# Attention output projection, moved from the end of each head pair into the attention loop, token tile by token tile

## The chip, the cores and the metric

The kernel runs on all 8 cores of one Trainium2 chip, each core with one batch element and no exchange between cores. The metric is device time in microseconds of the slowest core.

## The reference

One inference step of a two-layer encoder, width 1024, for a prompt of 2048 tokens and a sample of 16 tokens per batch element. Layer by layer:

```python
x = x + 0.5 * swiglu(rmsnorm(x), ...)      # ffn 0
x = x + even_mixer(rmsnorm(x), ...)        # layer 0: short conv and forgetting attention
x = x + 0.5 * swiglu(rmsnorm(x), ...)      # ffn 1
...                                        # layer 1: ffn 2, odd_mixer, ffn 3, final norm
```

The change lies in the attention of `even_mixer`, 8 heads of 64:

```python
s = einsum(q, k) * 64 ** -0.5 + c_q - c_k  # c: running sum of the log forget gates
s = where(k_pos <= q_pos, s, -inf)
yb = einsum(softmax(s), v)                 # the sample attends to 2048 cached keys and 16 new ones
y = concatenate([ya, yb]) @ w_out          # added to x
```

## The kernel before, in words

**Layout.** The residual stream `xT` stays on chip, transposed: 8 chunks of 128 channels (`DC`) by 2064 tokens. Tokens are cut in five tiles, `TT`: four prompt tiles of 512 (0 to 3) and the sample tile of 16 (number 4). The normalised input of the next layer is `xn`, in the same layout.

**Who orders the work.** The program is written out in full by Python. `p.op(engine, ...)` (L162) appends an instruction to that engine's list, and each engine executes its list in that order; a resource table (`Res`, `_add`, L96) derives the semaphore waits from what an instruction reads and writes. PSUM banks are exclusive resources. All matmuls go through the helper `mm` (L463), so the profile puts them on L464. Weights come through a queue on POOL (`WQ`).

**Attention** (L886 to L936) runs over four pairs of heads, `pr`. For a pair it computes Q and K of all five tiles (L894 to L910), stores K, and builds a list of groups. A group is one head and one tile of queries. Before the change the order is head 0: tiles 0, 1, 2, 3, sample; then head 1 likewise. Prompt tile Q has 4Q + 4 key blocks of 128, the last four of them diagonal and shorter; the sample group has 16 cached blocks and one new one, with 16 queries each.

`attn_run` (L835) turns the groups into steps, one for each key block. A step is: scores matmul into bank 2 or 3 (`emit_qk`, L841), exponential on ScalarE (L869), value matmul and a ones-matmul for the softmax sums (L871, L872). The scores of the next step are written ahead of the rest of the present one:

```python
emit_qk(0)
for si in range(len(steps)):
    if si + 1 < len(steps):
        emit_qk(si + 1)
    emit_rest(si)
```

At the last step of a group VectorE takes the reciprocal of the sums (L875) and writes the product to `ybT` (L877), the pair's attention output. Output banks alternate between groups (4, 5 and 6, 7).

**Projection.** When all ten groups of a pair are written, `project` (L603) multiplies `ybT` with the pair's 128 rows of the output weight: 8 chunks x 5 tiles, one matmul each, in two alternating banks, and VectorE adds each result to `xT` (L615). For pairs 0 to 2 the chunk is the outer loop. In the last pair the tile is the outer loop, and `tail_tiles` (L510) puts the next layer's norm of the tile before behind each tile: `norm_tile` (L481) squares on ScalarE (L487), eight ones-matmuls, logarithm and exponential on ScalarE (L491, L493), eight products on VectorE (L498). Its scratch for squares, `em_sq8`, lies on the pair's buffer for the cached K and V.

Of the kernel before, what the change touches and what calls it, by code (L numbers as in the profile page):

```python
# [10 lines left out]
ALU = mybir.AluOpType  # L11
# [3 lines left out]
DC = 8  # L15
SEQ = 2048
NS = 16
# [4 lines left out]
TT = [(0, 512), (512, 512), (1024, 512), (1536, 512), (2048, 16)]  # L22
# [281 lines left out]
def build_nc(stages=None):  # L304
# [39 lines left out]
    p = Prog()  # L344
    MARKS.clear()
    st = ExitStack()
    with st:
# [3 lines left out]
        xT = sb("xT", [128, DC, NT], F32)  # L351
        r_xT = [[p.res(f"xT{c}_{t}") for t in range(5)] for c in range(DC)]
# [16 lines left out]
        PS = [st.enter_context(nc.psum_tensor(f"ps{i}", [128, 512], F32)) for i in range(8)]  # L369
        r_ps = [p.res(f"ps{i}", excl=True) for i in range(8)]  # L370
# [55 lines left out]
        for t, (t0, n) in enumerate(TT):  # L426
            for c in range(DC):
# [8 lines left out]
              writes=[r_wstf])  # L436
# [20 lines left out]
        for g in range(8):  # L457
            p.op("dve", lambda e, g=g: e.tensor_tensor(out=wstm[:, g, :], in0=wst_f[:, g * 128:(g + 1) * 128],
                                                       in1=tri_f[:], op=ALU.mult),
# [3 lines left out]
        def mm(out, lhsT, rhs, start, stop, reads, writes):  # L463
            p.op("pe", lambda e: e.matmul(out, lhsT=lhsT, rhs=rhs, start=start, stop=stop, skip_group_check=True),  # L464
                 reads=reads, writes=writes)
# [162 lines left out]
        def even_mixer(nxt):  # L628
# [195 lines left out]
            r_ck = p.res("ck")  # L824
            k_ck = r_ck
            ybT = cv.bf16(NT)
            r_yb = p.res("yb")
            kst, r_kst = vst, r_vst
            pT = [cv.bf16(512) for _ in range(2)]
            r_pT = [p.res(f"pT{b}") for b in range(2)]  # L830
# [1 line left out]
            pcnt = [0]  # L832
            scnt = [0]

            def attn_run(groups):  # L835
                steps = []
                for gi, (hh, q0, nq, ktiles) in enumerate(groups):
                    for idx, kt in enumerate(ktiles):
                        steps.append((gi, idx, len(ktiles), hh, q0, nq, kt))

                def emit_qk(si):  # L841
                    gi, idx, nkt, hh, q0, nq, (kt_ap, v_ap, b_ap, nk, n0, rr) = steps[si]
                    rows = slice(hh * 64, hh * 64 + 64)
                    sb_ = 2 + (si % 2)
                    sps = PS[sb_]
                    diag = n0 is not None
                    n0_ = n0 if diag else 0
                    N = nq - n0_
                    dn = min(128, N) if diag else 0
                    QH = Qz[hh]  # L850
                    if diag:
                        mm(sps[:nk, 0:dn], ident_b[:nk, :nk], maskneg[:nk, 0:dn], True, False, [r_const], [r_ps[sb_]])
                        mm(sps[:nk, 0:dn], kt_ap, QH[:, q0 + n0_:q0 + n0_ + dn], False, True, [r_qk] + rr, [r_ps[sb_]])
                        if N > dn:
                            mm(sps[:nk, dn:N], kt_ap, QH[:, q0 + n0_ + dn:q0 + nq], True, True, [r_qk] + rr, [r_ps[sb_]])
                    else:
                        mm(sps[:nk, 0:N], kt_ap, QH[:, q0:q0 + nq], True, True, [r_qk] + rr, [r_ps[sb_]])

                def emit_rest(si):
                    gi, idx, nkt, hh, q0, nq, (kt_ap, v_ap, b_ap, nk, n0, rr) = steps[si]  # L860
                    rows = slice(hh * 64, hh * 64 + 64)
                    sb_ = 2 + (si % 2)
                    sps = PS[sb_]
                    obank = 4 + 2 * (gi % 2)
                    ops_, lps_ = PS[obank], PS[obank + 1]
                    n0_ = n0 if n0 is not None else 0
                    N = nq - n0_
                    pb_ = si % 2
                    p.op("act", lambda e: e.activation(out=pT[pb_][:nk, 0:N], in_=sps[:nk, 0:N], func=AF.Exp, bias=b_ap, scale=0.125),  # L869
                         reads=[r_ps[sb_], r_bias], writes=[r_pT[pb_]])  # L870
                    mm(ops_[:, n0_:nq], v_ap, pT[pb_][:nk, 0:N], idx == 0, idx == nkt - 1, [r_pT[pb_], r_V] + rr, [r_ps[obank]])  # L871
                    mm(lps_[:, n0_:nq], ones_b[:nk, :], pT[pb_][:nk, 0:N], idx == 0, idx == nkt - 1, [r_pT[pb_], r_const],  # L872
                       [r_ps[obank + 1]])
                    if idx == nkt - 1:
                        p.op("dve", lambda e: e.reciprocal(out=rl[rows, 0:nq], in_=lps_[rows, 0:nq]),  # L875
                             reads=[r_ps[obank + 1]], writes=[r_rl])
                        p.op("dve", lambda e: e.tensor_tensor(out=ybT[rows, q0:q0 + nq], in0=ops_[rows, 0:nq], in1=rl[rows, 0:nq], op=ALU.mult),  # L877
                             reads=[r_ps[obank], r_rl], writes=[r_yb])

                emit_qk(0)  # L880
                for si in range(len(steps)):
# [4 lines that stand above are left out]
            for pr in range(4):  # L886
                itA = wq.next()
                itO = wq.next()
                wA = itA.ap.rearrange("p (m c j) -> p m c j", m=2, c=DC)
                p.dma("pool", lambda e, pr=pr: e.dma_start(out=cKT[:, :], in_=ckt_in[pr * 128:(pr + 1) * 128, :]), k_ck,  # L890
                      writes=[r_ck])
                p.dma("pool", lambda e, pr=pr: e.dma_start(
                    out=cVb.rearrange("p j n -> p (j n)"), in_=cv_in[pr]), k_ck, writes=[r_ck])
                for t, (t0, n) in enumerate(TT):  # L894
                    b = t % 2
                    pq, pk = PS[b], PS[6 + b]
                    for c in range(DC):
                        mm(pq[:, :n], wA[:, 0, c, :], xn[:, c, t0:t0 + n], c == 0, c == DC - 1, [itA.res, r_xn[c][t]], [r_ps[b]])
                    for c in range(DC):
                        mm(pk[:, :n], wA[:, 1, c, :], xn[:, c, t0:t0 + n], c == 0, c == DC - 1, [itA.res, r_xn[c][t]], [r_ps[6 + b]])  # L900
                    p.op("act", lambda e, n=n, t0=t0, pq=pq: e.activation(out=Qz[0][0:64, t0:t0 + n], in_=pq[0:64, :n], func=AF.Copy),
                         reads=[r_ps[b]], writes=[r_qk])
                    p.op("act", lambda e, n=n, t0=t0, pq=pq: e.activation(out=Qz[1][64:128, t0:t0 + n], in_=pq[64:128, :n], func=AF.Copy),
                         reads=[r_ps[b]], writes=[r_qk])
                    p.op("act", lambda e, n=n, t0=t0, pk=pk: e.activation(out=KT[:, t0:t0 + n], in_=pk[:, :n], func=AF.Copy),
                         reads=[r_ps[6 + b]], writes=[r_qk])
                    p.op("dve", lambda e, n=n, b=b, pk=pk: e.tensor_copy(out=kst[b][:, :n], in_=pk[:, :n]),
                         reads=[r_ps[6 + b]], writes=[r_kst[b]])
                    p.dma("sp", lambda e, n=n, b=b, t0=t0, pr=pr: e.dma_start(
                        out=kT_o[pr * 128:(pr + 1) * 128, t0:t0 + n], in_=kst[b][:, :n]), r_kst[b], reads=[r_kst[b]])  # L910
                wq.release(itA)
                groups = []
                for hh in range(2):
                    h = 2 * pr + hh
                    rows = slice(hh * 64, hh * 64 + 64)
                    for Q in range(4):
                        kts = []
                        for j in range(4 * Q + 4):
                            n0 = (j - 4 * Q) * 128 if j >= 4 * Q else None
                            bi = bidx[(Q, j)]  # L920
                            kts.append((KT[:, j * 128:(j + 1) * 128], Vb[:, j, pr * 128:(pr + 1) * 128],
                                        biasP[:, bi * 8 + h:bi * 8 + h + 1], 128, n0, []))
                        groups.append((hh, Q * 512, 512, kts))
                    kts = []
                    for j in range(16):
                        kts.append((cKT[:, j * 128:(j + 1) * 128], cVb[:, j, :], biasS[:, j * 8 + h:j * 8 + h + 1],
                                    128, None, [r_ck]))
                    kts.append((KT[:, SEQ:NT], Vb[0:16, 16, pr * 128:(pr + 1) * 128],
                                biasS[0:16, 128 + h:128 + h + 1], 16, 0, []))
                    groups.append((hh, SEQ, NS, kts))  # L930
                attn_run(groups)
                if pr == 3:
                    set_sq8(em_sq8)
                project([itO], [ybT[:, :]], [r_yb], bank0=(4 if pr == 3 else 6), nxt=(nxt if pr == 3 else None))
                wq.release(itO)
            p.barrier()  # L936

# [354 lines left out]
```

How the kernel before makes its waits and increments, by code:

```python
        def run(e, eng):  # L196
            for o in streams[e]:
                for name, val in o.waits.items():
                    if isinstance(name, DmaKey):
                        eng.wait_ge(name.sem, 16 * val)
                    else:
                        eng.wait_ge(esem[name], streams[name][val - 1].inc_count)
                ins = o.fn(eng)
                if o.is_dma:
                    ins.then_inc(o.key.sem, 16)
                elif o.need_inc:
                    ins.then_inc(esem[e], 1)
            if e == "sp":
                for s, v in final:
                    eng.wait_ge(s, v)
```

## Time and profile before

| | us |
|---|---|
| median of two runs | 3771.53 (3718.85 and 3824.21) |
| the profiled execution, whole | 3725.07 |
| span of its slowest core, first to last instruction | 3723.3 |
| TensorE matmuls busy | 3114.6 (84%) |
| VectorE busy | 1381.1 (37%) |
| ScalarE busy | 865.8 (23%) |

All times of instructions below are microseconds from the start of the slowest core's span. The attention of this kernel lies between about 909 and 1449. PE is TensorE's matmuls, PEld its weight loads, DVE VectorE, ACT ScalarE, POOL GpSimd, SP SyncE. PEclk is the granted TensorE clock as a share of 2.4 GHz: 0.5 is 1.2 GHz. Matmuls are pipelined, so their busy time overlaps and includes latency. In a timeline row, "x2" are two instructions merged, and the bracket gives the idle time before and what ended it.

### The profile page before, as it was taken

To read this page: it belongs to the slowest core of one execution; us is meant where nothing else is said; L and a number is where in the kernel's file an instruction comes from. 1 tells how busy PE (TensorE), PEld (TensorE's weight loads), DVE (VectorE), ACT (ScalarE), POOL (GpSimd) and SP (SyncE) were. 2 spreads that over 40 slices of the span, in tenths; PEclk is the share of its full clock that TensorE was granted. 3 is DMA by queue.
4 is the path that set the end of the run, shared out by engine and by line. 5 is a ranking of instruction groups with operands and counts; after the bars stand their busy time and mean duration, and the time that the engine had idled before them with its cause. 6 is when DMAs were issued, how large, how long until landed. Compare 5 with 4: busy or idle time off the path is not lost.

```text
span 3723.3 us, 46448 instructions; the slowest of 8 cores (3694.1 to 3723.3 us)
## 1 busy us (share of the span) xinstructions
PE 3114.6 (84%) x16014; PEld 1396.6 (38%) x16014; DVE 1381.1 (37%) x2356; ACT 865.8 (23%) x1675; POOL 125.9 (3%) x247
## 2 busy tenths in 40 slices
PE   2999997876777777999998999987897875999996
PEld 0444443334332332444443444432453332444442
DVE  2333325443444444333333333335322025333325
ACT  2111112001554462111122111125201534111112
POOL 0000000000000000000000000000000000000000
PEclk9999997787887797999998999998669987999997
DMA  4322120331001001212121211202001000222112
GB/s 127 52 35 35 23 40 6 40 72 33 12 18 29 18 12 23 35 35 35 18 45 29 35 35 31 37 10 43 18 0 25 1 0 1 52 35 35 23 23 92
DMA packets 55155, 118.04 MB, mean 32 GB/s; under 512 B 12273, under 2 KB 14705, under 8 KB 54930
## 3 DMA queue, kind: packets, MB, share of 16 engines
q0 software_dynamic: 33408, 88.11, 14.5%
q1 hardware_dynamic: 21522, 26.96, 2.3%
q8 instruction: 137, 2.24, 0.3%
q14 instruction: 88, 0.72, 0.1%
HBM read 186.01 MB, written 17.14 MB: 55 GB/s over the span
## 4 chain that ended last, share of the span: by engine, by line
PE 74%; DVE 8%; ACT 7%; issue 6%; DMA 3%; SPq 1%; DVEq 0%; ACTq 0%; POOL 0%; POOLq 0%
PE ps L464 74%; ACT arena L869 3%; DVE arena L498 2%; DVE xT L615 2%; DVE xT L579 2%; ACT arena L1102 1%; SPq L428 1%; DMA arena<-ssc 1%; DMA vv<-arena 1%; ACT arena L491 0%; ACT arena L493 0%; DMA yT<-arena 0%; DVEq L202 0%; ACT L970 0%; DMA poolA<-owa 0%
## 5 line engine op out<-in xcount | busy, mean ns | idle before, releaser
L464 PE MATMUL ps<-arena,poolA 128*128 128x512 bf16 (+1 forms) x8320 | 1530.4, 343 | 62.2 <-ACT arena L970 27.6
L464 PE MATMUL ps<-arena,poolB 128*128 128x512 bf16 (+1 forms) x4160 | 891.1, 351 | 274.2 <-DVE xT L579 148.1
L464 PEld LDWEIGHTS ps<-arena,poolA 128*128 128x128 bf16 x8320 | 704.2, 99 | 886.2 <-issue 161.4
L464 PEld LDWEIGHTS ps<-arena,poolB 128*128 128x128 bf16 x4160 | 337.7, 99 | 823.8 <-issue 571.2
L564 DVE TENSOR_TENSOR arena<-ps,arena 128x512 bf16<-128x512 f32 (+1 forms) x440 | 258.8, 588 | 982.6 <-PE ps L464 977.8
L562 ACT ACTIVATE arena<-ps 128x512 bf16<-128x512 f32 (+1 forms) x440 | 226.1, 515 | 1608.7 <-PE ps L464 1608.7
L579 DVE SCALAR_TENSOR_TENSOR xT<-ps,xT 128x512 f32<-128x512 f32 (+1 forms) x800 | 457.0, 586 | 336.5 <-PE ps L464 336.2
L464 PE MATMUL ps<-arena 128*128 128x512 bf16 (+4 forms) x1628 | 341.4, 308 | 112.4 <-ACT arena L869 75.6
L464 PE MATMUL ps<-arena,ones_b 128*128 128x512 bf16 (+3 forms) x736 | 218.9, 343 | 84.5 <-ACT arena L487 83.7
L464 PEld LDWEIGHTS ps<-arena 128*128 128x128 bf16 x1628 | 141.0, 98 | 290.1 <-issue 194.8
L869 ACT ACTIVATE arena<-ps,arena 128x512 bf16<-128x512 f32 (+5 forms) x456 | 225.5, 518 | 101.6 <-PE ps L464 98.6
L464 PE MATMUL ps<-arena,ones_f 1*128 1x128 f32 (+4 forms) x414 | 160.2, 495 | 44.7 <-ACT arena L1142 36.9
L615 DVE TENSOR_TENSOR xT<-ps,xT 128x512 f32<-128x512 f32 (+1 forms) x280 | 154.3, 584 | 80.5 <-PE ps L464 80.4
L875 DVE RECIPROCAL arena<-ps 64x512 f32<-64x512 f32 (+1 forms) x40 | 109.4, 2735 | 193.0 <-PE ps L464 192.8
L498 DVE SCALAR_TENSOR_TENSOR arena<-xT,pv_sb,arena 128x512 bf16<-128x512 f32 (+1 forms) x240 | 136.9, 643 | 88.1 <-ACT arena L493 63.8
L487 ACT ACTIVATE arena<-xT 128x512 bf16<-128x512 f32 (+1 forms) x280 | 130.3, 533 | 41.2 <-DVE xT L579 31.1
L395 POOL DMA_DIRECT2D poolA<-wgu x88 | 46.7, 531 | 2654.4 <-PE ps L464 2654.2
L464 PEld LDWEIGHTS ps<-arena,ones_f 1*128 1x128 f32 (+1 forms) x414 | 100.7, 296 | 81.3 <-issue 65.9
L464 PEld LDWEIGHTS ps<-arena,ones_b 128*128 128x128 bf16 x736 | 75.3, 102 | 136.1 <-issue 117.9
L464 PE MATMUL ps<-poolB,arena 128*128 128x512 bf16 (+3 forms) x408 | 71.2, 324 | 11.6 <-DVE arena L741 11.2
L491 ACT ACTIVATE arena<-ps 128x512 f32<-128x512 f32 (+1 forms) x35 | 18.0, 515 | 246.4 <-PE ps L464 222.0
L1147 DVE TENSOR_TENSOR arena<-arena 128x512 f32<-128x512 f32 (+1 forms) x5 | 2.9, 589 | 169.2 <-ACT arena L1145 169.2
(103 smaller groups left out, 786.7 us busy)
## 6 DMA issues: line engine op xcount, KB each, us to landing
poolA<-wgu POOLq DMA_DIRECT2D x88, 512.0 KB, 5.3
poolB<-wd POOLq DMA_DIRECT2D x88, 256.0 KB, 9.1
xT<-xT_in SPq DMA_DIRECT2D x32, 256.0 KB, 13.8
yT<-arena SPq DMA_DIRECT2D x32, 256.0 KB, 2.1
poolA<-ewa POOLq DMA_DIRECT2D x10, 512.0 KB, 8.5
vv<-arena SPq DMA_DIRECT2D x16, 256.0 KB, 2.8
kT<-arena SPq DMA_DIRECT2D x16, 256.0 KB, 2.1
poolA<-owa POOLq DMA_DIRECT2D x6, 512.0 KB, 10.7
```

What stands on the lines that cost most here:

```text
L395: return lambda e, ap: e.dma_start(out=ap, in_=src)
L428: p.dma("sp", lambda e, c=c, t0=t0, n=n: e.dma_start(out=xT[:, c, t0:t0 + n], in_=x_in[c * 128:(c + 1) * 128, t0:t0 + n]), r_xT[c][t], wri ...
L464: p.op("pe", lambda e: e.matmul(out, lhsT=lhsT, rhs=rhs, start=start, stop=stop, skip_group_check=True), reads=reads, writes=writes)
L487: p.op("act", lambda e, c=c: e.activation(out=sq8[:, c, :n], in_=xT[:, c, t0:t0 + n], func=AF.Square), reads=[r_xT[c][t]], writes=[r_sq8[c]])
L498: p.op("dve", lambda e, c=c, gs=gs: e.scalar_tensor_tensor(out=xn[:, c, t0:t0 + n], in0=xT[:, c, t0:t0 + n], scalar=gs, in1=rstd[:, :n], o ...
L562: p.op("act", lambda e, b=b, n=n, gps=gps: e.activation(out=sg[b][:, :n], in_=gps[:, :n], func=AF.Silu), reads=[r_ps[b]], writes=[r_sg[b]])
L564: p.op("dve", lambda e, b=b, n=n, t0=t0, ups=ups: e.tensor_tensor(out=hT[hb][:, fl, t0:t0 + n], in0=ups[:, :n], in1=sg[b][:, :n], op=ALU.m ...
L579: p.op("dve", lambda e: e.scalar_tensor_tensor(out=xT[:, c, t0:t0 + n], in0=yps[:, :n], scalar=0.5, in1=xT[:, c, t0:t0 + n], op0=ALU.mult, ...
L615: p.op("dve", lambda e: e.tensor_tensor(out=xT[:, c, t0:t0 + n], in0=yps[:, :n], in1=xT[:, c, t0:t0 + n], op=ALU.add), reads=[r_ps[b], r_x ...
L869: p.op("act", lambda e: e.activation(out=pT[pb_][:nk, 0:N], in_=sps[:nk, 0:N], func=AF.Exp, bias=b_ap, scale=0.125), reads=[r_ps[sb_], r_b ...
L875: p.op("dve", lambda e: e.reciprocal(out=rl[rows, 0:nq], in_=lps_[rows, 0:nq]), reads=[r_ps[obank + 1]], writes=[r_rl])
L1102: p.op("act", lambda e, db=db, j=j, cc=cc: e.activation(out=dg[db][:, j, :], in_=ident_f[:], func=AF.Copy, scale=pv[:, PV_DW + j * 4 + cc: ...
```

## The change

Groups are built by `prompt_group` and `sample_group` and ordered by tile: both heads' sample groups, then both heads of tile 0, of tile 1, 2 and 3. When the second head of a tile has been written, `attn_run` calls `tile_done`, which writes that tile's projection, `proj_tile`: eight matmuls of one chunk each, and eight additions. Pairs 0 to 2 alternate between banks 0 and 1, the last pair uses bank 0 alone and leaves bank 1 to the norm. In the last pair `proj_tile` also writes the norm of the tile finished before it; the norm of tile 3 follows at the end. `ybT` has five resources, one for each tile. `project` is no longer called for the attention.

```diff
-            r_yb = p.res("yb")
+            r_ybt = [p.res(f"yb{t}") for t in range(5)]
...
-            def attn_run(groups):
+            def attn_run(groups, tile_done):
...
                         p.op("dve", ... ybT[rows, q0:q0 + nq] ...,
-                             reads=[r_ps[obank], r_rl], writes=[r_yb])
+                             reads=[r_ps[obank], r_rl], writes=[r_ybt[min(q0 // 512, 4)]])
+                        if gi in tile_done:
+                            tile_done[gi]()
...
-                groups = []
-                for hh in range(2):
...
-                attn_run(groups)
-                if pr == 3:
-                    set_sq8(em_sq8)
-                project([itO], [ybT[:, :]], [r_yb], bank0=(4 if pr == 3 else 6), nxt=(nxt if pr == 3 else None))
+                groups = [sample_group(0), sample_group(1)]
+                tiles_order = [4]
+                for Q in range(4):
+                    groups += [prompt_group(0, Q), prompt_group(1, Q)]
+                    tiles_order.append(Q)
+                last = pr == 3
+                if last:
+                    set_sq8(em_sq8)
+                prev = [None]
+
+                def proj_tile(t, itO=itO, last=last):
+                    t0, n = TT[t]
+                    for c in range(DC):
+                        b = 0 if last else (c % 2)
+                        mm(PS[b][:, :n], itO.ap[:, c * 128:(c + 1) * 128], ybT[:, t0:t0 + n], True, True, [itO.res, r_ybt[t]], [r_ps[b]])
+                        p.op("dve", ... xT[:, c, t0:t0 + n] = PS[b][:, :n] + xT[:, c, t0:t0 + n] ...,
+                             reads=[r_ps[b], r_xT[c][t]], writes=[r_xT[c][t]])
+                    if last:
+                        if prev[0] is not None:
+                            norm_tile(prev[0], nxt[0], ssb=1, final=nxt[1])
+                        prev[0] = t
+
+                tile_done = {2 * i + 1: (lambda t=t: proj_tile(t)) for i, t in enumerate(tiles_order)}
+                attn_run(groups, tile_done)
+                if last:
+                    norm_tile(prev[0], nxt[0], ssb=1, final=nxt[1])
                 wq.release(itO)
```

## Rows read from the trace of the kernel before

**Rows 1.** The chain that ended last, shares of the span by engine and line.

```profile
PE ps L464 74%; ACT arena L869 3%; DVE arena L498 2%; DVE xT L615 2%; DVE xT L579 2%; ACT arena L1102 1%; SPq L428 1%; DMA arena<-ssc 1%; DMA vv<-arena 1%; ACT arena L491 0%; ACT arena L493 0%; DMA yT<-arena 0%; DVEq L202 0%; ACT L970 0%; DMA poolA<-owa 0%
```

**Rows 2.** Busy time by window, pair 1's attention and projection: PE, PEld, DVE, ACT, POOL, PEclk, DMA.

```profile
1047.00:1131.50 84.50, 62.86 (x405) 29.42 (x401) 34.08 (x22) 57.52 (x118) 1.05 (x2) 0.91 0.06 10
1131.50:1161.00 29.50, 19.41 (x42) 4.37 (x43) 21.26 (x40) 0.00 (x0) 0.53 (x1) 0.50 0.21 36
```

**Rows 3.** Timeline at the end of pair 1, to the next pair's first matmul.

```profile
1130.63 0.17 PE L464 MATMUL ps<-arena,ones_b 16*128 16x16 bf16 x1
...
1131.27 0.18 DVE L877 TENSOR_TENSOR arena<-ps,arena 64x16 bf16<-64x16 f32 x1
...
1131.60 1.01 PE L464 MATMUL ps<-arena,poolB 128*128 128x512 bf16 x2 [0.80 <-DVE arena L877]
1132.29 1.29 DVE L615 TENSOR_TENSOR xT<-ps,xT 128x512 f32<-128x512 f32 x2 [0.84 <-PE ps L464]
...
1133.12 1.18 PE L464 MATMUL ps<-arena,poolB 128*128 128x512 bf16 x2 [0.52 <-DVE xT L615]
...
1160.38 0.59 PE L464 MATMUL ps<-arena,poolA 128*128 128x512 bf16 x1
```

**Rows 4.** Timeline at the end of a prompt group inside pair 1's attention.

```profile
1068.52 0.22 PE L464 MATMUL ps<-arena,ones_b 128*128 128x128 bf16 x1
...
1068.58 0.38 PE L464 MATMUL ps<-arena 128*128 128x512 bf16 x1
...
1068.85 3.35 DVE L875 RECIPROCAL arena<-ps 64x512 f32<-64x512 f32 x1 [5.97 <-PE ps L464]
...
1069.66 0.38 PE L464 MATMUL ps<-arena 128*128 128x512 bf16 x1 [0.71 <-ACT arena L869]
...
1072.30 0.68 DVE L877 TENSOR_TENSOR arena<-ps,arena 64x512 bf16<-64x512 f32 x1
```

**Rows 5.** Timeline, ScalarE, full steps of attention at the full clock.

```profile
1102.21 1.33 ACT L869 ACTIVATE arena<-ps,arena 128x512 bf16<-128x512 f32 x2 [0.58 <-PE ps L464]
...
1103.95 1.33 ACT L869 ACTIVATE arena<-ps,arena 128x512 bf16<-128x512 f32 x2 [0.40 <-PE ps L464]
```

**Rows 6.** Timeline of the last pair's projection and norms, up to the next layer.

```profile
1388.61 0.17 PE L464 MATMUL ps<-arena,ones_b 16*128 16x16 bf16 x1
...
1401.26 2.42 PE L464 MATMUL ps<-arena,ones_b 128*128 128x512 bf16 x8
...
1403.77 0.60 ACT L491 ACTIVATE arena<-ps 128x512 f32<-128x512 f32 x1 [6.91 <-PE ps L464]
...
1405.00 4.25 ACT L487 ACTIVATE arena<-xT 128x512 bf16<-128x512 f32 x8
1405.19 5.39 DVE L498 SCALAR_TENSOR_TENSOR arena<-xT,pv_sb,arena 128x512 bf16<-128x512 f32 x8 [2.93 <-ACT arena L493]
...
1441.48 0.33 PE L464 MATMUL ps<-arena,poolB 128*128 128x16 bf16 x2 [0.27 <-DVE xT L615]
...
1442.08 0.33 PE L464 MATMUL ps<-arena,poolB 128*128 128x16 bf16 x2 [0.27 <-DVE xT L615]
...
1442.36 3.57 PE L464 MATMUL ps<-arena,ones_b 128*128 128x512 bf16 x8
...
1448.63 16.53 PE L464 MATMUL ps<-arena,poolA 128*128 128x512 bf16 x71
```

**Rows 7.** Busy time by window: three restarts of dense matmuls, then two idle stretches.

```profile
1031.90:1037.90 6.00, 6.00 (x25) 2.55 (x25) 1.10 (x3) 1.78 (x3) 0.00 (x0) 0.85 0.02 4
1088.40:1096.40 8.00, 6.98 (x31) 2.92 (x32) 3.28 (x3) 4.53 (x9) 0.00 (x0) 0.58 0.00 0
1348.30:1354.30 6.00, 4.97 (x22) 2.18 (x23) 2.76 (x1) 3.52 (x7) 0.00 (x0) 0.76 0.01 3
583.40:589.70 6.30, 0.00 (x0) 0.01 (x1) 6.12 (x10) 4.22 (x9) 0.00 (x0) 0.75 0.00 1
1404.20:1411.30 7.10, 0.00 (x0) 0.00 (x0) 6.11 (x10) 4.96 (x10) 0.00 (x0) 0.85 0.00 0
```

More of the change, by code:

```diff
@@ L911, in even_mixer, with prompt_group, sample_group @@
                 wq.release(itA)
-                groups = []
-                for hh in range(2):
+                def prompt_group(hh, Q):
                     h = 2 * pr + hh
[L915 to L923, printed above, removed]
+                    kts = []
+                    for j in range(4 * Q + 4):
+                        n0 = (j - 4 * Q) * 128 if j >= 4 * Q else None
+                        bi = bidx[(Q, j)]
+                        kts.append((KT[:, j * 128:(j + 1) * 128], Vb[:, j, pr * 128:(pr + 1) * 128],
+                                    biasP[:, bi * 8 + h:bi * 8 + h + 1], 128, n0, []))
+                    return (hh, Q * 512, 512, kts)
+                def sample_group(hh):
+                    h = 2 * pr + hh
                     kts = []
@@ L929, in even_mixer @@
                                 biasS[0:16, 128 + h:128 + h + 1], 16, 0, []))
-                    groups.append((hh, SEQ, NS, kts))
-                attn_run(groups)
-                if pr == 3:
-                    set_sq8(em_sq8)
-                project([itO], [ybT[:, :]], [r_yb], bank0=(4 if pr == 3 else 6), nxt=(nxt if pr == 3 else None))
+                    return (hh, SEQ, NS, kts)
+                groups = [sample_group(0), sample_group(1)]
[5 more added lines that the diff above has]
+                if last:
+                    set_sq8(em_sq8)
+                prev = [None]
[4 more added lines that the diff above has]
+                        mm(PS[b][:, :n], itO.ap[:, c * 128:(c + 1) * 128], ybT[:, t0:t0 + n], True, True, [itO.res, r_ybt[t]], [r_ps[b]])
+                        p.op("dve", lambda e, c=c, b=b: e.tensor_tensor(out=xT[:, c, t0:t0 + n], in0=PS[b][:, :n], in1=xT[:, c, t0:t0 + n], op=ALU.add),
+                             reads=[r_ps[b], r_xT[c][t]], writes=[r_xT[c][t]])
[7 more added lines that the diff above has]
+                    norm_tile(prev[0], nxt[0], ssb=1, final=nxt[1])
                 wq.release(itO)
```

## The prediction

> **What bounds the kernel now.** I read the chain of waits first. Its summary [rows 1] puts 74% of the span on TensorE, all of it recorded at L464, the line of the helper `mm`. So what an edit costs is what it does to TensorE's order of work. Then the busy time by stage [rows 2]: a pair's attention takes about 84 us at a granted clock of 0.91, the 29.5 us of projection behind it run at 0.50, with TensorE's busy time inflated by latency and VectorE busy for 21.3 us. The projection is neither TensorE's nor VectorE's throughput but a loop between the two. The timeline shows that loop [rows 3]: a matmul into a bank starts at 1131.60, the addition that empties it at 1132.29, the next matmul into the same bank at 1133.12. That is 0.69 + 0.83, 1.53 us for a bank (1.52 by the rounded rows), and with two banks two chunks every 1.53 us. From the last softmax-sum matmul (1130.63) to the first matmul of the next pair (1160.38) a pair pays 29.75 us; in the last pair the same stretch, with the norms, runs from 1388.61 to 1448.63, 60.0 us [rows 6]. These are what the change can save. Last I looked at the end of a prompt group inside attention [rows 4]: VectorE begins the reciprocal at 1068.85 and needs 3.35 us for it, the product starts at 1072.30, and TensorE does not care: it goes on at 1068.58 with the next group.
>
> **The change, part by part.** TensorE executes matmuls in the order written. `attn_run` writes the scores of step si+1, then the value and sum matmuls of step si, then (new) the projection of the tile. Behind the last sum matmul of a tile nothing stands ahead of the projection, and the projection needs `ybT`, which the reciprocal and the product still have to make.
>
> 1. The added wait, once for each prompt tile. From the start of the last sum matmul: 0.33 to the reciprocal, 3.45 to the product's start, 0.68 for it [rows 4], 0.15 to the matmul (1131.27 + 0.18 to 1131.60 [rows 3]), 4.61; the old next matmul came 0.06 later [rows 4], so 4.55 us are new. Queued behind it on TensorE are the scores of step si+2, the value matmul of si+1, and through them all of ScalarE's exponentials. In the old kernel the only such wait was the sample group's, 0.97 us (1130.63 to 1131.60), because its reciprocal is 16 wide. That one stays.
>
> 2. The projection of a prompt tile, pairs 0 to 2: eight chunks on banks 0 and 1. Three loops of 1.53, then 0.59 to the eighth matmul (the offset inside a group of two: 1.18 less 0.59), and 0.42 for it: 5.60 us [rows 3]. The additions still hold TensorE; only the last two lie beside attention. The sample tile: 0.97, then seven steps at 0.60 for two [rows 6] and 0.17, 3.2 us.
>
> 3. Second head of the first tile: head 0's reciprocal and product hold VectorE for 4.2 us, while head 1's group of four short steps takes 3 to 4 us, so the second reciprocal starts late. Bounds 0 and 1.1; I take 0.7.
>
> 4. What is given back: at each change to the next prompt tile the value matmul used to wait 0.71 us for the exponential [rows 4]; now that is done in the meantime. Three times 0.7, 2.1 us.
>
> Pair 0, 1 or 2 is then 3.2 + 4 x (4.55 + 5.60) + 0.7 - 2.1 = 42.4 us against 29.75: 12.65 more, 38.0 for three.
>
> 5. The last pair projects on bank 0 alone (bank 1 is the norm's). One bank is one loop: 7 x 1.53 + 0.42 = 11.13 us for a prompt tile, 7 x 0.60 and its ends, 5.3 us, for the sample tile. Bounds for a prompt tile: 5.6 (two banks' rate) and 11.1; the row of a bank's own loop is the nearest, so I take it. The Trainium skill, "TensorE: Matmul & The Clock Gate", section "HAM oscillation — how this bites in real kernels", reports a kernel in which double-buffering PSUM brought no further gain. By that rule the second bank is worth nothing and the sum would be 22 us less, about 3786. The two-banks-in-1.53 cadence of rows 3 speaks against it here.
>
> 6. The norm of the tile before goes into TensorE's and ScalarE's queues behind each projection. Its squares (4.25 us for eight) run while TensorE waits for the reciprocal, covered. Its eight ones-matmuls take 2.42 to 3.57 us [rows 6], 3.2 on average over the four. Then step si+1's exponential stands behind the logarithm and the exponential of the norm: 0.09 to the first, 1.23 for the two (1403.77 to 1405.00), 0.66 for its own [rows 5] and 0.2 to the matmul, 2.2 us. For the 16-wide sample tile I estimate 2.2 for matmuls and chain together. VectorE's eight products (5.39 us) now lie beside attention, since the next reciprocal is at least 10 us away; if that cover were gone they would cost 5.4 each. Behind the last tile the norm of tile 2 and then that of tile 3 follow: 0.09 + 1.23 + 4.25 of squares and 0.5, 6.1 us in place of 2.2.
>
> Last pair: sample 5.3; first tile 4.55 + 0.7 + 11.13 + 2.2 = 18.6; second and third 4.55 + 11.13 + 3.2 + 2.2 = 21.1 each; fourth 4.55 + 11.13 + 3.2 + 6.1 = 25.0; less 2.1: 89.0 us against 60.0, 29.0 more. What this hides (VectorE's products, ScalarE's squares) is less than what it adds.
>
> 7. The clock. TensorE idle for 6.3 us lost its full clock (granted 0.75, so half of the stretch was at 1.2 GHz), in another idle stretch of 7.1 us it held for 5 us [rows 7]; the projection ran at 0.50 throughout [rows 2]. A wait of 4.6 us and 5.6 to 11 us of sparse matmuls will therefore leave it at 1.2 GHz. After dense work resumes it stays there: 6 x 0.15 / 0.5 = 1.8 us, 6.7 and 2.9 in the three stretches shown, 3.5 on average over the seven of this phase. A full step takes 0.87 us at 2.4 GHz [rows 5] and, bound by three matmuls of 0.42 to 0.43 us, 1.28 at 1.2, so 3.5 us cost 1.1. There are four more such starts in a pair (both heads' order puts the sample groups first): 4.4 us for each of three pairs, 13.2, and half of it, 2.2, in the last, where the norm's dense matmuls may warm it. Together 15.4; bounds 0 and twice that.
>
> 8. At no cost: the two sample groups first (same steps, still bound by the exponential's latency); POOL's loads of the cached K and V, which were issued in the old kernel only when the last sample group was done, can start a whole attention earlier; nothing else of POOL's or SP's queue moves, and if they should still come late they would have to be 84 us late to hold anything. Five `ybT` resources in place of one add no wait that TensorE does not have anyway.
>
> Sum: 38.0 + 29.0 + 15.4 = 82.4 us. The profiled execution took 3725.07 us (span 3723.3), so 3807.5 us, 2.2% more. The median given, 3771.53, lies between two runs 105 us apart; I forecast against the profiled execution and the lower run (3718.85), which agree.
>
> **Rivals.** *The clock stays up.* Idle stretches differ in how long 2.4 GHz holds (3 us and 5 us in rows 7). If it outlasts wait and projection, each loop is 0.2 shorter: 1.0 for each of 12 prompt tiles, 1.6 for each of the last four, 0.8 for three norms, and point 7 falls away, 12 + 6.4 + 2.4 + 15.4 = 36 less: 3771. Against it: 0.50 over the whole old projection. The Trainium skill, same page, section "HAM oscillation — how this bites in real kernels", says that repeated idle gaps put TensorE back to the slow clock and each burst starts cold; that is the forecast's side.
>
> *The clock stays down.* Bursts between stalls are short in the first two tiles. If the low clock lasts 10 us after each of the four starts and not 3.5, 6.5 x 0.32 x 4 = 8.3 a pair, 33 in all: 3841. One of the seven stretches had 6.7 us, so it is not remote.
>
> *True overlap, the other side.* If TensorE had attention work ahead of each projection, the wait and the addition loops would be covered. Place: between the last sum matmul of a tile and the first projection matmul; it decides as soon as steps worth over 4.6 us stand between them. Then pairs 0 to 2 pay about 9 us of matmuls in place of 29.75, 62 saved, and the last about 27 in place of 60, 33 saved: 3630. The wait then has TensorE busy in the profile. Against it: the written order has one scores matmul there, and it is issued before the sum matmul. This is also the case in which the change does what its name says; I think it does not.
>
> **How the numbers follow.** Forecast 0.60, clock up 0.15, clock down 0.20, true overlap 0.05. The forecast's own range is 3785 to 3830 from points 3, 5, 6 and 7. Reaching to both clock cases gives 3762 to 3862. The line of 2% (about what a measurement of this kernel tells from no change) is at 3799.6: of the forecast's 0.60, 0.39 lies above it and 0.21 below; clock down gives 0.19 above and 0.01 below; clock up's 0.15 is within 2%; true overlap is the only faster case. Slower 0.58, same 0.37, faster 0.05.
>
> **What would show it.** TensorE idle before its projection matmuls, put down to the product at L877: 16 times some 4.5 us (4 times 0.80 before). Additions of the last pair 1.5 us apart, of the others two in 1.5. The granted clock at 0.5 in these stretches. Norm products of the last pair beside attention. A wrong forecast shows as waits for L877 that are short or missing, as a projection at clock 1.0, or as additions closer than their loops.

## The result

| | before | after |
|---|---|---|
| median, all runs | 3777.79 us (10 runs, from 3712.13) | 3802.9 us (11 runs, from 3784.55) |
| profiled execution's slowest span | 3723.3 us | 3801.5 us |
| ratio, after to before | | 1.0216, 95% interval 1.0181 to 1.0251 |

The ratio compares undisturbed runs alone; the median of before also holds four disturbed runs above 4000 us, which is why 3802.9 against 3777.79 looks smaller. The change makes the kernel 2.2% slower, about 80 us, and the interval lies on both sides of the 2% line.

**Where the time went.** The copy of K for storing (L907 before, L909 after) marks the start of each pair, and the load of ScalarE's function table the start of the next layer. VectorE's and ScalarE's timelines of the kernel before, on its slowest core:

```profile
1037.17 0.69 DVE L907 COPY arena<-ps 128x512 f32<-128x512 f32 x1 [4.87 <-ACT arena L905]
...
1166.26 0.69 DVE L907 COPY arena<-ps 128x512 f32<-128x512 f32 x1 [5.47 <-ACT arena L905]
...
1295.37 0.69 DVE L907 COPY arena<-ps 128x512 f32<-128x512 f32 x1 [6.05 <-ACT arena L905]
...
1455.02 1.28 ACT L562 ACT_TABLE_LOAD   x1 [1.55 <-PE ps L464]
```

and of the kernel after, on its slowest core:

```profile
1056.58 0.69 DVE L909 COPY arena<-ps 128x512 f32<-128x512 f32 x1 [5.30 <-ACT arena L907]
...
1199.91 0.69 DVE L909 COPY arena<-ps 128x512 f32<-128x512 f32 x1 [5.33 <-ACT arena L907]
...
1343.40 0.69 DVE L909 COPY arena<-ps 128x512 f32<-128x512 f32 x1 [5.21 <-ACT arena L907]
...
1534.67 1.28 ACT L562 ACT_TABLE_LOAD   x1 [5.68 <-DVE arena L498]
```

Pairs take 129.1 us before (1037.17 to 1166.26, and again 129.1) and 143.3 to 143.5 after: 14.2 to 14.4 more. The last pair with its norms takes 159.7 before (1295.37 to 1455.02) and 191.3 after: 31.6 more. With the first pair (from 909.9 and 912.1: 127.3 against 144.5) the stage is 77 us longer. What comes after it takes as long as it did (2268.3 against 2266.8 us), so nearly all of the difference is in this stage. These are two different cores; each core set against itself, the stage grew by 73.5 to 75.2 us, 13.6 to 14.4 in each of pairs 1 and 2.

The view of who waited for whom, TensorE's waits for VectorE and for the exponential over the stage, in total, times and longest; first before, then after:

```profile
PE ps L464 <- ACT arena L869: 75.6, 216, 1.0
PE ps L464 <- DVE xT L615: 55.5, 85, 7.2
PE ps L464 <- DVE arena L877: 4.2, 7, 0.8
```

```profile
PE ps L464 <- DVE arena L877: 79.7, 20, 5.8
PE ps L464 <- ACT arena L869: 60.7, 193, 1.9
PE ps L464 <- DVE xT L949: 48.3, 83, 0.9
```

The wait for the product at L877 grew from 4.2 us to 79.7 us in 20 pieces: the answer to [rows 4], where TensorE passed the same reciprocal without a stop. The wait for the additions fell only from 55.5 to 48.3, although they were the thing to be overlapped: by pair, from 9.9 to 6.2 us in pairs 0 to 2, while in the last pair, now on one bank, it rose from 25.8 to 29.4. The wait for the exponential fell by 14.9, the part that is given back, all of it in pairs 0 to 2.

One tile of pair 1 after the change, in the timeline:

```profile
1115.65 0.22 PE L464 MATMUL ps<-arena,ones_b 128*128 128x128 bf16 x1
...
1115.98 3.36 DVE L875 RECIPROCAL arena<-ps 64x512 f32<-64x512 f32 x1 [2.12 <-PE ps L464]
...
1119.44 0.69 DVE L877 TENSOR_TENSOR arena<-ps,arena 64x512 bf16<-64x512 f32 x1
...
1120.28 1.01 PE L464 MATMUL ps<-arena,poolB 128*128 128x512 bf16 x2 [4.41 <-DVE arena L877]
...
1121.81 0.58 PE L464 MATMUL ps<-arena,poolB 128*128 128x512 bf16 x1 [0.52 <-DVE xT L949]
```

TensorE's last sum matmul of the group starts at 1115.65, VectorE begins at 1115.98, and the projection can start at 1120.28: 4.63 us, of which 4.41 are idle. The loop behind it (1120.28, 1121.81) is that of [rows 3], 1.53 us. The end of the last pair:

```profile
1501.29 0.22 PE L464 MATMUL ps<-arena,ones_b 128*128 128x128 bf16 x1
...
1505.92 0.58 PE L464 MATMUL ps<-arena,poolB 128*128 128x512 bf16 x1 [4.41 <-DVE arena L877]
...
1507.45 0.58 PE L464 MATMUL ps<-arena,poolB 128*128 128x512 bf16 x1 [0.94 <-DVE xT L949]
...
1516.62 0.58 PE L464 MATMUL ps<-arena,poolB 128*128 128x512 bf16 x1 [0.94 <-DVE xT L949]
...
1517.00 3.62 PE L464 MATMUL ps<-arena,ones_b 128*128 128x512 bf16 x8
...
1526.72 7.73 PE L464 MATMUL ps<-arena,poolA 128*128 128x512 bf16 x32
```

One bank: matmuls at 1505.92 and 1507.45, an idle 0.94 us in each round, the eighth at 1516.62. From there to the next layer's first matmul (1526.72) another 10.1 us of norms. The windows of the same kernel in pair 1, from the wait for the product through the projection into attention, busy times by engine and then PEclk:

```profile
1118.00:1121.00 3.00, 0.72 (x2) 0.14 (x2) 2.06 (x3) 0.00 (x0) 0.00 (x0) 0.57 0.00 0
1121.00:1127.00 6.00, 4.75 (x10) 1.10 (x10) 5.13 (x8) 0.42 (x1) 0.00 (x0) 0.50 0.00 0
1127.00:1129.00 2.00, 2.00 (x7) 0.61 (x6) 0.00 (x0) 0.95 (x2) 0.00 (x0) 0.58 0.00 0
1129.00:1149.00 20.00, 14.42 (x79) 5.92 (x77) 6.71 (x3) 13.46 (x22) 0.00 (x0) 1.00 0.00 1
```

The clock is 0.50 in the projection, as [rows 2] had it. It had already fallen in the wait: 3 x 0.43 / 0.5 = 2.6 of the 3 us up to 1121.0 are at 1.2 GHz, so it fell at about 1118.4, TensorE's last matmul having started at 1115.65. Attention goes on at 1125.85 (its first matmul), and 2 x 0.42 / 0.5 = 1.7 us of the two behind 1127.0 are low, so the full clock is back at about 1128.7, 2.8 us later. Read the same way, the restarts behind the other projections of pairs 1 and 2 took 2.1 to 3.2 us.

### The profile page after: what moved, and what is told of

It is laid out like the page before. It is cut to its first block, busy times and chain, and to the rows that moved or that the text cites. A ratio compares the mean times of both kernels' runs of the same rounds, so it can differ in the third digit from the quotient of the medians.

```text
span 3801.5 us, 46351 instructions; the slowest of 8 cores (3772.3 to 3801.5 us)
## 1 busy us (share of the span) xinstructions
PE 3134.2 (82%) x16014; PEld 1401.2 (37%) x16014; DVE 1384.1 (36%) x2356; ACT 867.5 (23%) x1675; POOL 125.9 (3%) x247
## 4 chain that ended last, share of the span: by engine, by line
PE 73%; DVE 10%; ACT 7%; issue 6%; DMA 2%; SPq 1%; DVEq 0%; ACTq 0%; POOL 0%; POOLq 0%
PE ps L464 73%; ACT arena L869 3%; DVE arena L498 2%; DVE arena L875 2%; DVE xT L579 2%; DVE xT L949 1%; ACT arena L1127 1%; SPq L428 1%; DMA vv<-arena 1%; DMA arena<-ssc 1%; ACT arena L491 0%; DVE arena L877 0%; ACT arena L493 0%; DMA yT<-arena 0%; DVEq L202 0%
## 5 line engine op out<-in xcount | busy, mean ns | idle before, releaser
L464 PE MATMUL ps<-arena 128*128 128x512 bf16 (+5 forms) x1628 | 358.4, 319 | 98.0 <-ACT arena L869 60.7
L869 ACT ACTIVATE arena<-ps,arena 128x512 bf16<-128x512 f32 (+3 forms) x456 | 228.4, 519 | 205.5 <-PE ps L464 201.3
L464 PEld LDWEIGHTS ps<-arena 128*128 128x128 bf16 (+1 forms) x1628 | 144.8, 101 | 289.9 <-issue 201.4
L498 DVE SCALAR_TENSOR_TENSOR arena<-xT,pv_sb,arena 128x512 bf16<-128x512 f32 (+1 forms) x240 | 137.0, 643 | 85.5 <-ACT arena L493 66.3
L464 PEld LDWEIGHTS ps<-arena,ones_b 128*128 128x128 bf16 (+1 forms) x736 | 77.1, 105 | 140.3 <-issue 123.9
```

Source lines behind the costliest of these rows:

```text
L498: p.op("dve", lambda e, c=c, gs=gs: e.scalar_tensor_tensor(out=xn[:, c, t0:t0 + n], in0=xT[:, c, t0:t0 + n], scalar=gs, in1=rstd[:, :n], o ...
```

## The experiments

Stage times are those of a pair and of the last pair, by the same marks as above. Before: 129.1 to 129.9 (pairs 1 and 2 of all cores) and 159.8. After: 143.3 to 143.5 and 191.3.

**Order alone.**

```diff
-                attn_run(groups, tile_done)
-                if last:
-                    norm_tile(prev[0], nxt[0], ssb=1, final=nxt[1])
+                attn_run(groups, {})
+                project([itO], [ybT[:, :]], r_ybt, bank0=(4 if pr == 3 else 6), nxt=(nxt if pr == 3 else None))
```

> The changed kernel with its tile-by-tile group order, but the whole projection (and the last pair's norms) behind the pair's attention, two banks, as before. Theory of the waits: the order itself costs little; the last group is now a prompt group, so each pair shows one wait of about 4.5 us for the reciprocal where before it was 0.8, 4 x 3.6 = 15 us, and nothing else: 0.4% over before, some 60 us under the changed kernel. Rival, order and clock: if putting the sample groups together and the heads side by side is what costs (restarts at the slow clock), most of the 78 us stay: 1.5 to 2% over before.

Measured: ratio to before 1.0042 (1.0021 to 1.0063); pairs 133.0, last 163.5, 3.3 to 4.0 us over before. That is the one new wait for each pair, as expected. The new order of groups costs nothing else that can be seen. TensorE's waits:

```profile
PE ps L464 <- DVE xT L615: 55.4, 85, 7.2
PE ps L464 <- DVE arena L877: 21.6, 10, 4.4
```

The additions hold it as they did (55.5 us), and the product now for 21.6 in place of 4.2.

**Two banks in the last pair.**

```diff
-                        b = 0 if last else (c % 2)
+                        b = c % 2
...
-                            norm_tile(prev[0], nxt[0], ssb=1, final=nxt[1])
+                            norm_tile(prev[0], nxt[0], ssb=6, final=nxt[1])
```

> The changed kernel, but the last pair's projection alternates between banks 0 and 1 and its norm uses bank 6. Theory: one bank is a loop of 1.53 us, two give two chunks in it, so the four prompt tiles take 5.6 in place of 11.1 us and the sample tile 2 us less: 24 us under the changed kernel, 0.6%. Rival (the rule that a second PSUM bank brings nothing where TensorE waits anyway): no difference.

Measured: 1.0119 (1.0079 to 1.0158); pairs as in the changed kernel, last 165.3 us in place of 191.3, 26 us less (the ratios differ by 0.97%, 36 us, with intervals of some 0.4% on each; the stage is the sharper measure). The wait for the additions over the stage shows where:

```profile
PE ps L464 <- DVE arena L877: 79.8, 20, 5.9
...
PE ps L464 <- DVE xT L949: 24.4, 63, 0.9
```

24.4 us in place of 48.3, with the wait for the product unchanged. That is 24 of the 26 us; the other 2 were not traced. The Trainium skill's remark ("TensorE: Matmul & The Clock Gate", "HAM oscillation — how this bites in real kernels") that double-buffering PSUM gave one kernel no further gain does not carry over: here a second bank is worth 26 us in one pair.

**Reciprocals twice, after the change.**

```diff
                         p.op("dve", lambda e: e.reciprocal(out=rl[rows, 0:nq], in_=lps_[rows, 0:nq]),
                              reads=[r_ps[obank + 1]], writes=[r_rl])
+                        p.op("dve", lambda e: e.reciprocal(out=rl[rows, 0:nq], in_=lps_[rows, 0:nq]),
+                             reads=[r_ps[obank + 1]], writes=[r_rl])
```

> The changed kernel with every reciprocal issued twice. Theory of the waits: each of the 16 prompt tiles shows another 3.45 us on TensorE, and the first tile of each pair another 3.4, where head 1's reciprocal queues behind head 0's: 55 + 14 = 69 us over the changed kernel, 1.8%. Rival, the wait does not bind TensorE (order, clock or additions cost): within 10 us of the changed kernel.

Measured: 1.0439 (1.038 to 1.0499), 2.2% or 83 us over the changed kernel; pairs 161.9 and 163.4, last 211.0 to 212.2. The product's wait:

```profile
PE ps L464 <- DVE arena L879: 147.9, 19, 12.7
```

147.9 us less 79.7 is 68.2 us for the stage, against 69 expected. All of the added reciprocal time is on the path. The stage as a whole grew by some 79 us (697 to 701 against 620 to 623); the 10 us more were not traced, but the granted clock of the stage fell from 0.78 to 0.74 with it (core 0).

**Reciprocals twice, before the change.** The same edit in the kernel before.

> The kernel before with every reciprocal issued twice. Theory: there the reciprocals lie beside the next group's attention, so doubling them costs only where VectorE falls behind a short group, under 4 us in all: same as before within 0.2%. Rival, VectorE's load in attention binds in both kernels: 50 us or more over before.

Measured: 1.0074 (1.0035 to 1.0113), 28 us; pairs 133.1 to 133.7 on most cores, last 164.4 to 166.3. By the stage it is some 19 us on cores 0 to 5 (564 to 567 against 545 to 548: 4 to 7.5 in the first pair, mostly 3.5 to 4 in each of the next two, 4.5 to 6.7 in the last); cores 6 and 7 took 576 and 573, core 6 at a granted clock of 0.77 in place of 0.82. Either way the size is a miss, where I gave under 4. The timeline on core 0, and TensorE's waits there:

```profile
1045.15 3.35 DVE L875 RECIPROCAL arena<-ps 64x512 f32<-64x512 f32 x1 [5.39 <-PE ps L464]
1048.60 3.35 DVE L877 RECIPROCAL arena<-ps 64x512 f32<-64x512 f32 x1
...
1052.88 0.58 PE L464 MATMUL ps<-arena 128*128 128x512 bf16 x1 [2.91 <-DVE arena L879]
1052.91 3.35 DVE L875 RECIPROCAL arena<-ps 64x512 f32<-64x512 f32 x1 [0.17 <-DVE arena L879]
```

```profile
PE ps L464 <- DVE arena L879: 26.1, 10, 4.4
```

After tile 0 the doubled reciprocal keeps VectorE until 1052.91, when tile 1's is already waiting (idle 0.17). The output banks come free late, and the next but one group's value matmul stands for it, 2.91 us at 1052.88 and 26.1 us in all, where the kernel before had 4.2. So VectorE had only a few microseconds of slack behind the short groups. Still, the same edit costs 19 us of the stage before and 79 after (28 and 83 by the ratios): the change took the cover off the reciprocal.

**Warm wait.** What is added is work whose result nothing reads.

```diff
+                    if t < 4:
+                        for _ in range(20):
+                            mm(PS[1][:, :512], ones_b[:], KT[:, 0:512], True, True, [r_qk, r_const], [r_ps[1]])
                     for c in range(DC):
```

> The changed kernel, with 20 matmuls of 512 columns into bank 1, whose result nobody reads, ahead of the projection of each prompt tile: 20 x 0.215 = 4.3 us, the length of the wait. It leaves the wait as it is and takes the slow clock away. Theory: the wait's own time stays; granted clock 1.0 through the projection, each bank loop 0.2 us shorter (12 tiles x 1.0 and 4 x 1.6 = 18 us) and the restarts at 1.2 GHz gone (5 to 15 us): 25 us under the changed kernel, still 1.4% over before. Rival, the clock is the main loss: 50 us or more less. Rival, the clock falls in the projection anyway: no gain.

Measured: 1.0158 (1.0136 to 1.0179), 0.6% or some 21 us under the changed kernel by the ratios, 14 by the stage (606 to 608 us), against 25 expected; pairs 140.0, last 188.0. Pair 1 on core 4, TensorE's timeline in the projection of tile 1, and the windows of wait, projection and the attention behind:

```profile
1102.87 0.38 PE L464 MATMUL ps<-arena,poolB 128*128 128x512 bf16 x1 [0.73 <-DVE xT L952]
...
1104.19 0.38 PE L464 MATMUL ps<-arena,poolB 128*128 128x512 bf16 x1 [0.35 <-DVE xT L952]
```

```profile
1095.40:1101.50 6.10, 5.78 (x33) 2.74 (x31) 4.05 (x2) 1.49 (x3) 0.00 (x0) 1.00 0.00 0
1101.50:1107.00 5.50, 3.36 (x12) 1.02 (x12) 4.87 (x8) 0.20 (x1) 0.00 (x0) 1.00 0.00 0
1107.00:1115.00 8.00, 6.76 (x36) 2.57 (x35) 0.29 (x1) 6.24 (x10) 0.00 (x0) 1.00 0.00 0
```

At the full clock the bank's loop is 1.32 us (1102.87 to 1104.19) in place of 1.53. Tile by tile in pair 1: from the product of tile 1 to the next reciprocal 15.4 us against 17.1 after the change, of tile 2 19.7 against 20.7, of tile 3 to the key copy 12.0 against 12.7; of tile 0 13.6 and 13.6. There the wait is longer (5.7 us after the change): the 20 matmuls end 1.41 us before it does, and one round into the projection the loop is back at 1.53. Only around tile 1 does the clock stay up throughout: a restart cost 0.9 us there (tile 1's difference less the 0.85 of its loops).

The run does not take all of the slow clock away: over the stage the granted clock is 0.87, after 0.78 in the changed kernel (core 0). But the kernel before had 0.82. With less time at 1.2 GHz than the kernel before, this one is still 1.6% slower, so the clock is a small part of the slowdown.

**Projection six steps later.**

```diff
                         if gi in tile_done:
-                            tile_done[gi]()
+                            late.append((si + 6, tile_done[gi]))
...
                     emit_rest(si)
+                    while late and late[0][0] <= si:
+                        late.pop(0)[1]()
+                while late:
+                    late.pop(0)[1]()
```

> The changed kernel, but the projection of a tile is written six attention steps after the tile's last step (that of tile 3 at the end, as it was). Theory of the waits: TensorE works while VectorE makes the reciprocal; 12 prompt waits of 4.55 us less the 0.7 us they gave back, 46 us, and 3 us at the sample tiles: about 49 us under the changed kernel, 0.8% over before. Rival, additions cost as much wherever they stand and are what binds: no more than 10 us less.

Measured: 1.005 (1.0031 to 1.0068), 1.7% or 62 us under the changed kernel, somewhat more than the 49 expected, and not faster than before; pairs 126.4 to 129.8, last 177. The waits:

```profile
PE ps L464 <- DVE xT L954: 64.1, 109, 2.6
PE ps L464 <- DVE arena L877: 18.6, 4, 4.8
```

Four waits for the product are left, those of tile 3, and the additions hold TensorE for 64.1 us. The reciprocal is covered, the additions are not. Why it is 13 us more than expected was not traced; the granted clock rose with it, from 0.80 in pair 1 of the changed kernel to 0.86 or 0.89 here. Which of the two a pair gets varies: on core 0 pair 1 took 127.0 us at 0.89 and pair 2 129.7 at 0.86, on core 2 it is the other way round (129.8 at 0.86, then 127.2 at 0.89).

**The two together.** The deferral with `b = c % 2` in the last pair (the norm keeps bank 1).

> The deferral by six steps together with two banks for the last pair's projection (the norm keeps bank 1). If the two costs are separate they add: the deferral's 62 us and most of the 26 us that two banks were worth in the last pair, here some 18 to 24 us, since bank 1 is shared with the norm: 0.999 to 1.000 of before. If the single bank only mattered because TensorE was waiting anyway, no gain over the deferral alone (1.005).

Measured: 1.0 (0.9983 to 1.0018); last pair 157 to 158 us, 20 less than with the deferral alone. The two costs are separate, and without them the change is a draw. The additions still hold TensorE for 46.2 us of the stage: a block of eight chunks is not hidden by standing six steps later in TensorE's queue.

**Spread.** One chunk per step, ahead of the step's value matmul, never in a group's first six steps; sample groups last in pairs 0 to 2. The whole projection and the norms are there, cut in pieces (`qa` and `qb` are lists of such pieces; `free` also leaves out a group's last step).

```diff
                         if gi in tile_done:
-                            tile_done[gi]()
+                            qa.extend(tile_done[gi]())
...
+                    free = idx >= 6 if nq == 512 else (idx >= 12 or gi % 2 == 1) and idx % 2 == 0
+                    if free and qa and not (idx == steps[si][2] - 1):
+                        qa.pop(0)()
+                    elif qb:
+                        qb.pop(0)()
                     emit_rest(si)
...
-                groups = [sample_group(0), sample_group(1)]
+                groups = sg_ + pg_ if last else pg_ + sg_
...
+                def proj_chunks(t, itO=itO, last=last):
+                    def one(c):
+                        b = c % 2
...
+                        if last and c == DC - 1:
+                            qb.extend(norm_parts(t, nxt[0]))
+                    return [lambda c=c: one(c) for c in range(DC)]
```

> Projection written one chunk at a time, one matmul and one addition per attention step, between the next scores and the value matmul, and never in the first six steps of a group, where VectorE is at its reciprocal; two banks; sample groups last in pairs 0 to 2, so the pair ends with the short reciprocal; the last pair's norms also cut to one instruction per step. If waits and the bank loop are the whole cost of the projection, both go beside attention: pairs 0 to 2 pay some 7 us in place of 29.75, the last some 30 in place of 60, 95 us under before, ratio 0.975. Rival, attention has no room (ScalarE and VectorE make its steps longer, TensorE's 0.22 us a chunk adds up): 0.99 to 1.0.

Measured: 0.9747 (0.9726 to 0.9768), 2.5% or 94 us faster than before, as expected; pairs 105.5 to 106.0, last 138.0. TensorE in attention, on core 3:

```profile
1040.58 0.22 PE L464 MATMUL ps<-maskneg,ident_b 128*128 128x128 bf16 x1
1040.63 0.27 PE L464 MATMUL ps<-arena 128*128 128x128 bf16 x2
1040.74 0.38 PE L464 MATMUL ps<-arena,poolB 128*128 128x512 bf16 x1
1040.96 0.33 PE L464 MATMUL ps<-arena 128*128 128x384 bf16 x1
...
1041.39 0.38 PE L464 MATMUL ps<-arena,poolB 128*128 128x512 bf16 x1
```

The chunk at 1040.74 (`poolB` is the output weight) stands between scores and value matmul, nothing waits, and the next one follows at 1041.39. The waits of the stage:

```profile
PE ps L464 <- ACT arena L897: 48.1, 135, 1.3
...
PE ps L464 <- DVE arena L905: 11.7, 7, 3.2
...
PE ps L464 <- DVE xT L988: 9.5, 16, 4.7
```

The product's 79.7 has become 11.7, the additions' 48.3 has become 9.5, and even the exponential's wait, 75.6 before, is 48.1: chunks stand in gaps that attention has anyway. The granted clock of the stage is 0.87, against 0.82 before (core 0). A pair without its projection took 129.1 - 29.75 = 99.4 us; with it, spread, 105.7. So 32 prompt chunks, eight sample chunks and their waits cost some 6 us in place of 29.75.

**Spread, without the guard.**

```diff
-                    free = idx >= 6 if nq == 512 else (idx >= 12 or gi % 2 == 1) and idx % 2 == 0
+                    free = nq == 512 or idx % 2 == 0
```

> The spread version without its guard: the first chunk of a tile is written one step after the tile's last step, while VectorE is still at the reciprocal; the additions still lie one by one beside attention. Theory of the waits: the first chunk of each tile holds TensorE for the reciprocal and the product, four times in pairs 0 to 2 and three times more in the last than with the guard, 15 x 3.9 = 58 us over the spread version, ratio 0.990. Rival, that spreading the additions was the whole gain: no difference from the spread version (0.975).

Measured: 0.9981 (0.9956 to 1.0005), 87 us over the guarded version; pairs 126.1 to 126.5, last 153 to 154. TensorE on core 4, one tile's chunks, and the wait:

```profile
925.45 0.59 PE L464 MATMUL ps<-arena,poolB 128*128 128x512 bf16 x1 [4.20 <-DVE arena L905]
...
929.51 0.38 PE L464 MATMUL ps<-arena,poolB 128*128 128x512 bf16 x1
...
930.39 0.38 PE L464 MATMUL ps<-arena,poolB 128*128 128x512 bf16 x1
...
931.25 0.38 PE L464 MATMUL ps<-arena,poolB 128*128 128x512 bf16 x1
```

```profile
PE ps L464 <- DVE arena L905: 76.1, 19, 7.7
```

The first chunk stands 4.20 us for the product, then seven follow, one in each step (0.87 us apart in the rows shown). It is more than the 58 us expected; the wait for the product alone is 76.1 - 11.7 = 64.4 us. Without the six steps of distance nearly all of the 94 us is gone. With the distance but as one block (the run above, with two banks) there was no gain either, so it takes both.

## Why the prediction was right and wrong

**The number.** The forecast 3807.5 us is 4.6 above the measured median and inside the range, and the mechanism, an exposed wait for the product behind every tile, is the one that was found. The step that failed in the number is the last one, from the sum to a time: "The median given, 3771.53, lies between two runs 105 us apart; I forecast against the profiled execution and the lower run". Against 3725.07 us the sum is 2.2%, and 2.16% was measured, so the base was the right one. But the time that came of it is only 0.95% over the median that was given, less than the change that was found. The size should have been stated as a ratio beside the time.

**Term by term.** The sum was 82.4 us, the stage measured 77 (73.5 to 75.2 core by core). That it came so near is in part luck, since errors in it cancel. The terms that were mis-sized are points 4 and 7.

- *Points 1 and 2, wait and loops.* 4.55 us forecast, 4.41 idle in the rows above and 79.7 us in all; doubled reciprocals added 68.2 us to it. The loops are 1.53 us as read. From the last sum matmul to the next matmul behind the projection, the five tiles of pair 1 take 45.6 us, where points 1 to 3 add up to 44.5. Right, and shown.
- *Point 3, head 1 of the first tile.* 5.7 to 5.8 us is the longest wait there, 1.3 more than on other tiles, where I took 0.7 and bounded it by 1.1. Too small.
- *Point 4, given back.* The exponential's wait fell by 14.9 us, against 8.4 forecast: by 4.0 to 5.9 in each of pairs 0 to 2, where I had 2.1, and by 0.2 in the last. Mis-sized, in the change's favour.
- *Point 5, one bank.* Its surplus was 26 us against 22 to 24. Right.
- *Point 6, norms.* From the last sum matmul (1501.29) to the next layer's first matmul (1526.72) 25.4 us, forecast 25.0. To that matmul the last pair grew by 30.1 us, against 31.2 with its share of point 7. The other 1.5 of the 31.6 lie behind it: the table load now waits for VectorE's last norm products (5.68 us, <-DVE arena L498), which it did not before.
- *Point 7, the clock.* A restart took 2.1 to 3.2 us at 1.2 GHz in pairs 1 and 2, where I had 3.5, and cost 0.9 where I had 1.1. There were three restarts more in a pair and not four (before: after head 0's sample group and after the projection; after the change: after the samples, tiles 0, 1, 2 and 3). Three at 0.9 are 2.6 us a pair in place of 4.4. The balance of pair 1 says about the same: it grew by 14.2 us, wait and projection by 45.6 - 29.75 = 15.8, some 4.8 were given back (the mean of pairs 0 to 2), and 3.2 are left for the clock. So 13.2 us were forecast for pairs 0 to 2, and some 8 to 10 is what the runs leave room for. Mis-sized, against the change.
- *Point 8, order at no cost.* 3.3 to 4.0 us a pair for the exposed prompt group, nothing else. Right; POOL's earlier loads neither cost nor gained anything visible.

**The rivals.** The clock stays up: refuted by 0.50 in each projection. The clock stays down, with 10 us at 1.2 GHz after each restart: refuted by 2.1 to 3.2 us in pairs 1 and 2. True overlap: it did not happen, but its condition (work of over 4.6 us ahead of the projection) is what a gain needs. With the guard the spread version reached 0.9747, 94 us where that rival priced 95; without it the gain is gone. What that rival had wrong is that distance alone suffices: the deferred block still paid for its additions.

**What stays open.** The spread version changes several things at once beside the guard (sample groups last, norms in pieces, two banks); how its 94 us divide among them was not measured. Without the guard the stage is 78 us longer than with it (20.6 a pair, 15.6 at the last), 14 more than the wait for the product explains; where those lie was not traced (the granted clock of the stage is 0.83 on core 4, where the spread version has 0.87 on core 0).

## What to carry to other kernels

Moving a dependent block earlier in an in-order queue need not overlap anything: written right behind its producer, it exposes the producer's latency once per piece. Ask what stands between producer and consumer in that queue, and put at least the producer's whole chain (here reciprocal and product, 4.5 us, six steps) there. And a loop of matmul and addition that is bound by latency (1.53 us a bank for 0.43 us of matmul) was hidden only when it was written one chunk at a time between independent matmuls; moved as a block, six steps later and on two banks, it came out even with the kernel before.

## What the runs showed of the hardware that was not expected

- Matmuls of 0.22 us put one by one into attention steps of 0.87 us lengthened a pair by some 6 us with the waits included, where 32 x 0.22 = 7 us of TensorE time went in. TensorE's wait for the exponential fell with it, from 75.6 to 48.1 us in the stage. A pair also ran at a higher granted clock (0.89 in pair 1 on core 3, 0.81 before), so the gaps need not be all of it.
- A bank's loop depends little on the clock: 1.53 us at 1.2 GHz and 1.32 at 2.4. The matmul is 0.43 or 0.22 us of it; the rest is the addition (0.69) and the time between the two engines.
- In the deferral, pair 1 took 127.0 us at a granted clock of 0.89 and pair 2 129.7 at 0.86 (core 0; on core 2 the reverse). That is 28 and 36 us at 1.2 GHz, so a microsecond at the slow clock cost about 0.3 us here.
- In the kernel before, a second reciprocal of 3.35 us, beside attention throughout, still cost 0.74%: at a VectorE busy share of 37% there was no slack behind the short groups.
